# Down projections of two transformer blocks: one pass over the high and low halves of the activations instead of two

## The diff under test

In the down projections alone, the activations' high and low parts are stored side by side, so that one matmul streams 512 columns (256 high, 256 low) through a block of w_hi into the whole bank. The second matmul of the block streams the 256 high columns through w_lo and adds them to the bank's second half. Per block there are two matmuls and two weight loads in place of three and three; the columns streamed are the same 768. VectorE then adds the two halves of the bank to the residual in two operations, the second waiting for the first.

```diff
+        def multiply_pair(pe, k, o, pair, blocks, first, last, k0, i, lap):
+            pe.wait_ge(lo_ready, k + 1 + i * lap)
+            bank = psum[o % 4]
+            for b in range(blocks):
+                w = slice(b * P, (b + 1) * P)
+                begin, end = first and b == 0, last and b == blocks - 1
+                pe.matmul(bank[:], w_hi[k % RING][:, w], pair[:, k0 + b, :, :].rearrange("p s t -> p (s t)"),
+                          start=begin, stop=False, skip_group_check=True)
+                mm = pe.matmul(bank[:, T:2 * T], w_lo[k % RING][:, w], pair[:, k0 + b, 0, :], start=False, stop=end,
+                               skip_group_check=True)
             mm.then_inc(slab_used, 1)
...
-                    multiply(pe, s1 + j, o1 + j // 2, act_hi, act_lo, blocks=HALF, first=j % 2 == 0,
+                    multiply_pair(pe, s1 + j, o1 + j // 2, act, blocks=HALF, first=j % 2 == 0,
                              last=j % 2 == 1, k0=HALF * (j % 2), i=i, lap=8)
...
         def residual_tile_dve(dve, s, o, r, gain, halves=1):
             dve.wait_ge(slab_used, s + halves)
+            if halves > 1:
+                dve.scalar_tensor_tensor(r, psum[o % 4][:, T:2 * T], gain, r, ALU.mult, ALU.add).then_inc(cross_in, 1)
+                crosses[0] += 1
+                dve.wait_ge(cross_in, crosses[0])
             dve.scalar_tensor_tensor(r, psum[o % 4][:, 0:T], gain, r, ALU.mult, ALU.add).then_inc(freed_v, 1)
...
-        act_hi = sb("act_hi", [P, KF, T], F32R)
-        act_lo = sb("act_lo", [P, KF, T], F32R)
+        act = sb("act", [P, KF, 2, T], F32R)
+        act_hi, act_lo = act[:, :, 0, :], act[:, :, 1, :]
```

More of the change, by code:

```diff
@@ L394, in build @@
         out_done = sem("out_done")
+        cross_in = sem("cross_in")
         def freed_by(o):
@@ L457, in multiply @@
                            first and b == 0, last and b == blocks - 1)
+            mm.then_inc(slab_used, 1)
+        def multiply_pair(pe, k, o, pair, blocks, first, last, k0, i, lap):
[8 more added lines that the diff above has]
+                               skip_group_check=True)
             mm.then_inc(slab_used, 1)
@@ L728, in residual_dve @@
                 residual_tile_dve(dve, s0 + halves * j, o0 + j, res[t][:, j, :], gain(j), halves)
+        crosses = [0]
         def residual_tile_dve(dve, s, o, r, gain, halves=1):
             dve.wait_ge(slab_used, s + halves)
+            if halves > 1:
+                dve.scalar_tensor_tensor(r, psum[o % 4][:, T:2 * T], gain, r, ALU.mult, ALU.add).then_inc(cross_in, 1)
+                crosses[0] += 1
+                dve.wait_ge(cross_in, crosses[0])
             dve.scalar_tensor_tensor(r, psum[o % 4][:, 0:T], gain, r, ALU.mult, ALU.add).then_inc(freed_v, 1)
```

## The program it belongs to

```
# conv_glu, four blocks' worth with swiglu; D_MODEL = 1024, D_FF = 2816
gate, val = jnp.split(h @ w_up, 2, axis=-1)
return (jax.nn.silu(dwconv3(gate, conv_w, conv_b)) * val) @ w_down
# swiglu
return (jax.nn.silu(h @ w_gate) * (h @ w_up)) @ w_down
...
x = x + g2 * conv_glu(hx2, ...)
x = x + 0.5 * swiglu(h, ...)
```

## Baseline

| | before |
|---|---|
| median of three runs | 2961.97 us |
| span of the profiled execution | 2966.8 us |
| TensorE matmul, busy share of the span | 90% |
| matmuls on the activations in the down projections, L442, L443, L444 | 1232 each |
| VectorE / ScalarE, busy share of the span | 62% / 48% |
| TensorE share of the chain that ended last | 77% |
| in the last down projection, 2906 to 2950 us: PE busy / DVE busy | 44.00 / 18.98 us of 44.00 |
| granted TensorE clock, 2920 to 2923 and 350.70 to 351.45 us | 1.00 and 1.00 |

### One profiled run, no edit

The page is one execution under the profiler, slowest core; times in us unless marked ns, Lnnn a source line. Parts: engine busy times, 40 slices in busy tenths (PEclk is TensorE's granted clock), DMA queues, the critical chain, the costliest instruction groups (busy, mean ns, idle before and its releaser), DMA issues.

```text
span 2966.8 us, 51349 instructions
## 1 busy us (share of the span) xinstructions
PE 2683.0 (90%) x20292; PEld 2514.8 (85%) x20292; DVE 1853.1 (62%) x2793; ACT 1424.9 (48%) x2186; POOL 425.7 (14%) x576
## 2 busy tenths in 40 slices
PE   6699999999987787799999888998999988899899
PEld 3575679999987687689999878898999987889899
DVE  6896646657648688866555555655555555565554
ACT  6465546646635444356454433345545533334453
POOL 2240001000007376510000101101000010100100
PEclk8898999999998799999999988899999998889999
DMA  7564314544533222145545322264544532226453
GB/s 294 194 246 154 116 57 147 197 169 167 208 125 108 100 93 79 58 142 190 178 156 202 125 80 83 72 213 142 196 172 155 203 126 84 77 74 211 142 200 112
DMA packets 106752, 433.76 MB, mean 146 GB/s; under 512 B 6384, under 2 KB 7408, under 8 KB 106096
## 3 DMA queue, kind: packets, MB, share of 16 engines
q1 hardware_dynamic: 106608, 431.81, 41.8%
HBM read 430.73 MB, written 1.05 MB: 146 GB/s over the span
## 4 chain that ended last, share of the span: by engine, by line
PE 77%; DVE 11%; ACT 4%; POOL 3%; issue 3%; DMA 2%; POOLq 0%; SPq 0%; ACTq 0%; DVEq 0%
PE bank L442 22%; PE bank L444 21%; PE bank L443 21%; PE bank L986 2%; PE bank L1510 2%; DVE w_lo L433 2%; PE bank L1001 2%; DMA raw<-in_ada 1%; DVE rstd L957 1%; POOL hg_p L1111 1%; ACT w_hi L424 1%; PE bank L1502 1%; PE bank L988 1%; PE bank L1009 1%; DVE raw_lo L524 1%
## 5 line engine op out<-in xcount | busy, mean ns | idle before, releaser
L442 PE MATMUL bank<-h_hi,w_hi 128*128 128x256 f32 x3744 | 1102.2, 294 | 55.6 <-DVE h_lo L640 23.6
L433 DVE TENSOR_TENSOR w_lo<-raw,w_hi 128x1024 fp32r<-128x1024 f32 (+1 forms) x674 | 886.5, 1329 | 366.8 <-ACT w_hi L424 364.6
L443 PE MATMUL bank<-h_lo,w_hi 128*128 128x256 f32 x3744 | 1078.1, 288 | 0.0
L444 PE MATMUL bank<-h_hi,w_lo 128*128 128x256 f32 x3744 | 1076.8, 288 | 0.0
L424 ACT ACTIVATE w_hi<-raw 128x1024 fp32r<-128x1024 f32 (+1 forms) x674 | 743.2, 1108 | 524.1 <-PE bank L444 522.8
L442 PEld LDWEIGHTS bank<-h_hi,w_hi 128*128 128x128 f32 x3744 | 736.1, 197 | 75.1 <-issue 54.5
L443 PEld LDWEIGHTS bank<-h_lo,w_hi 128*128 128x128 f32 x3744 | 738.8, 197 | 0.8
L444 PEld LDWEIGHTS bank<-h_hi,w_lo 128*128 128x128 f32 x3744 | 737.5, 197 | 0.0
L442 PE MATMUL bank<-act_hi,w_hi 128*128 128x256 f32 x1232 | 343.9, 279 | 0.0
L443 PE MATMUL bank<-act_lo,w_hi 128*128 128x256 f32 x1232 | 343.5, 279 | 0.0
L444 PE MATMUL bank<-act_hi,w_lo 128*128 128x256 f32 x1232 | 343.5, 279 | 0.0
(11 more groups left out here) (262 smaller groups left out, 3781.5 us busy)
## 6 DMA issues: line engine op xcount, KB each, us to landing
raw<-in_b_up SPq DMA_DIRECT2D x88, 1024.0 KB, 4.9
raw<-in_up SPq DMA_DIRECT2D x66, 1024.0 KB, 4.9
raw<-in_ada SPq DMA_DIRECT2D x48, 1024.0 KB, 5.0
raw<-in_b_down SPq DMA_DIRECT2D x32, 1408.0 KB, 6.0
raw<-in_down SPq DMA_DIRECT2D x24, 1408.0 KB, 6.2
raw<-in_hg_x SPq DMA_DIRECT2D x16, 1024.0 KB, 4.9
raw<-in_b_gla SPq DMA_DIRECT2D x16, 1024.0 KB, 4.9
raw<-in_b_ga SPq DMA_DIRECT2D x16, 1024.0 KB, 5.0
```

Of the source, the lines that this page charges most:

```text
L433: dve.tensor_tensor(w_lo[k % RING][:, 0:width], raw[p % RAW][:, place, 0:width], w_hi[k % RING][:, 0:width], ALU.subtract).then_inc(lo_rea ...
L442: pe.matmul(out_ap, a_hi, b_hi, start=start, stop=False)
L443: pe.matmul(out_ap, a_hi, b_lo, start=False, stop=False)
L444: return pe.matmul(out_ap, a_lo, b_hi, start=False, stop=stop)
```

## Measured

The edit hardly moved the run time (+0.45%).

| | before | after |
|---|---|---|
| median | 2963.01 us (4 runs, 2960.82 to 2966.68) | 2977.91 us (4 runs, 2975.88 to 2978.73) |
| ratio | | 1.0045, 95% interval 1.0032 to 1.0058 |
| span of the profiled execution | 2966.8 us | 2974.1 us |

The changed kernel is slower, by 14.9 us between the medians. The ratio in the table is not the quotient of the two medians, which would be 1.0050. The two profiled executions are only 7.3 us apart. First the page after, the groups of TensorE's lines in the down projections.

A forecast was written before the change was run, and what follows sets the result against it. The prediction took TensorE to set the time in the down projections: 4 us saved by the longer passes against 4 us of VectorE tails, a sum near zero, so 2961 us, range 2950 to 2968.

The forecast's parts named there:

- A pass costs 117.9 ns and a block of three 353.8 ns: Last down projection before the change: 24 passes of 256 columns take 2.83 us, so 117.9 ns each.
- the strongest way to slower: Down projections: 512 columns cost at least two passes of 256, nothing saved, tails stand alone, 2967 us; chance of slower 0.12.
- about 233 ns, 4 us saved: Down projections: the price taken for a pass of 512 columns, between 230 and 237 ns seen in the first attention.
- Most of the excess over 2.4 GHz seems to grow with the columns: TensorE passes: most of the 11 ns by which a pass exceeds 256 columns at 2.4 GHz grows with its columns.
- An excess paid once a pass: Down projections: excess independent of pass length, 512 columns take 224 ns and 14 us go; way to faster, 2952 us, faster 0.31.
- 0.6 us seven times: After each down projection's last tile: second residual operation of 425 ns plus about 0.15 us wait, 4 us lost in all.
- this second operation hides inside the projections: Inside a down projection: VectorE's second residual operation of 425 ns per tile fits within a tile of 7.8 us.

## Afterwards

### Why the prediction was wrong

The prediction forecast 2961 us, between 2950 and 2968, most likely without a change. Measured were 2977.91 us against 2963.01 us, ratio 1.0045.

The main cause is the pass of 512 columns. With it every block of every traced down projection takes 353 ns, 62.06 us a projection, at a granted clock of 1.00. Three passes of 256 columns take 340 ns a block and 59.82 us a projection wherever TensorE runs them at the faster of two paces, which was so in three projections of seven in the trace of the kernel before. With the long pass alone cut in two, and everything else of the change kept, the kernel took 2959.74 us against 2960.24 us of before (ratio 1.0000, 0.9988 to 1.0012).

- **"A pass costs 117.9 ns and a block of three 353.8 ns", taken as the price of all seven projections: the step that failed.** It was read from one projection, the last. The same instructions ran at 113.3 ns a pass in the second, third and fifth of the seven, whose windows are 59.82 us long in place of 61.99 us. So the kernel before had a faster pace to lose, and "the strongest way to slower" (512 columns cost as much as two passes of 256, nothing saved, 2967 us) was reckoned from the slow pace only. Against a pace of 113.3 ns everywhere, the long pass loses 7 x 2.25 = 16 us.
- **A long pass of "about 233 ns, 4 us saved".** With the short pass through w_lo left out, the long pass does take 233 to 234 ns. In the change it alternates with a short one, and there the starts lie 235 and 118 ns apart. So 353 ns a block stand where the slow pace had 353 ns, and nothing was saved in any projection.
- **"Most of the excess over 2.4 GHz seems to grow with the columns": this held.** One load fewer a block bought nothing: the weight loads' busy time fell from 61.99 to 53.9 us of a projection and its length stayed at 62 us. An excess paid once a pass would have put the long pass at 224 ns. The Trainium skill ("TensorE: Matmul & The Clock Gate", "Wait — 56ns, not 53.3ns?") gives such a fixed price: the columns at 2.4 GHz and some 2.5 ns a matmul, 215.7 ns for 512. No fp32r pass here was that cheap; the measurement decides, 233 to 235 ns. The Trainium skill ("TensorE: Matmul & The Clock Gate", "Step-by-step: what each phase is for") says that loading the next weights takes no read bandwidth from the running matmul. The trace agrees as far as it goes: with a third of the loads gone the columns streamed no faster than at the slow pace.
- **"0.6 us seven times" for the second VectorE operation after the last tile.** From the first operation to the second it is 0.46 us in the trace, and the kernel's end moved 0.45 us away from the last matmul. After the other six projections the next norm's reciprocal came 0.0 to 1.1 us later behind the last matmul, which with the end makes 3.1 us between the two traces. Not all of it is the operation's: with the operation left out, the reciprocal still came 0.95 us later after one projection. Without that operation the kernel took 2976.90 us (ratio 1.0043 against 1.0045 with it), so the timed runs don't resolve this term, and it isn't the cause of the loss.
- **That this second operation hides inside the projections: this held.** TensorE was busy without a gap in all of them, and with the long pass cut in two and the second operation kept, the time was that of before.

Why the kernel before has two paces was also tested. In three traces of kernels with three short passes a block (before, before with the new layout of the activations alone, and the change with its long pass cut in two), each projection runs at 113.3 ns at first and stalls once, for the activations' last low part. One spacing is then 168 to 173 ns long, and the pace after it went with its length: of 21 projections the ten with 170 or 171 ns went on at 113.3 ns, the eleven with 168, 169 or 173 ns at 117.8 ns. With two spare short passes put ahead of each half of a projection in the kernel before, so that the stall never came, all seven stayed at 113.3 ns, and the kernel took 2958.45 us against 2969.67 us (ratio 0.9968, 0.9956 to 0.9981). This explains the kernel before only: the pair of a long and a short pass has no stall in the trace and holds its pace from the first matmuls on.

This also bears on how the result is read. The median of the unchanged kernel was 2963.01 us where the change was timed, and 2960.24 and 2969.67 us in two later comparisons, on two different chips. Its spread is of the size that the number of slow projections would give (up to 15 us), but only one of its executions was traced, so that account of single runs is argued, not shown. The same holds for the part of the 14.9 us between the medians that goes beyond the 7.0 us found in the projections of the two traces. What makes a stream keep one pace or the other stays open, and so does why the pair holds the slower one in all 14 projections of the two traces that have it (the change, and the change without the second VectorE operation). Of the six runs without that operation two took 2970 us, 7 us less than the rest, and weren't traced, so whether the pair always holds it isn't shown.

### What to carry to other kernels

Cost a stream of matmuls by the spacing of its starts in every stretch where it runs, not in one: the same instructions at the same granted clock had two prices here (340 and 353 ns a block), and the faster one is what a change has to beat. A weight load that already lay under the matmuls was worth nothing here when it was taken away; fewer and longer passes are no gain unless the trace shows a longer pass that is cheaper per column. Where the pace of a stream is set when TensorE resumes from a short stall, removing the stall can give more than removing instructions.

### What the runs showed of the hardware that was not expected

- In the down projections a steady stream of fp32r passes of 256 columns kept a pace of 113.3 or 117.8 ns a pass for some 60 us, at a granted clock of 1.00 (2.4 GHz) in both, through dozens of VectorE and ScalarE operations beside it. A difference of a few nanoseconds in one stall (168, 169 or 173 against 170 or 171 ns) went with the choice.
- These are not the only paces. In the up projections of the kernel before (from width 1024 to the hidden width), passes of the same shape, three a block, cost 120.0 ns each, again at a granted clock of 1.00: 21 of them take 2.52 us between the two rows below. Why isn't shown.

```profile
676.14 0.28 PE L442 MATMUL bank<-h_hi,w_hi 128*128 128x256 f32 x1
...
678.66 0.28 PE L442 MATMUL bank<-h_hi,w_hi 128*128 128x256 f32 x1
```

- A pass of 512 fp32r columns took 233 to 234 ns on average in its own company and 235 ns beside a pass of 256 (118 ns); 512 columns at 2.4 GHz would be 213 ns.
